# The last residual of a decoder layer: ten of sixteen tiles summed by identity matmuls, another root, and a later wait for the reload

**Profiler page.** How to read it: one execution, slowest core, us unless ns; L and a number is a source line. 1 busy time by engine, 2 the same in 40 slices (tenths; PEclk the granted TensorE clock), 3 DMA queues, 4 the chain that set the end, 5 groups by cost and what they waited for, 6 DMA issues and landing times.

```text
span 1235.7 us, 25937 instructions
## 1 busy us (share of the span) xinstructions
PE 1165.7 (94%) x9153; PEld 1121.5 (91%) x9153; DVE 853.7 (69%) x1495; ACT 540.1 (44%) x769; POOL 162.5 (13%) x109
## 2 busy tenths in 40 slices
PE   8999977988989799999999999999999899999993
PEld 7889967966879699999999999999999899999992
DVE  4779899877447877777777777777776444444445
ACT  7333322434224664555545545455454343434341
POOL 4746765200000400000000000000000000000002
PEclk9999988999899999999999999999999899999997
DMA  8987856735885175555555555555556666666641
GB/s 300 319 262 252 274 182 205 252 121 174 293 290 178 36 241 194 168 181 181 166 188 169 179 182 168 187 170 176 185 166 194 203 182 180 179 185 175 185 138 70
DMA packets 81080, 238.76 MB, mean 193 GB/s; under 512 B 9440, under 2 KB 28992, under 8 KB 78704
## 3 DMA queue, kind: packets, MB, share of 16 engines
q1 hardware_dynamic: 75152, 225.40, 57.2%
q10 hardware_dynamic: 4480, 9.01, 2.2%
q0 software_dynamic: 1408, 3.84, 0.9%
HBM read 231.64 MB, written 24.16 MB: 207 GB/s over the span
## 4 chain that ended last, share of the span: by engine, by line
PE 83%; DVE 11%; DMA 3%; ACT 1%; issue 1%; SPq 0%; DVEq 0%; POOL 0%; ACTq 0%; POOLq 0%
PE bank L1312 26%; PE bank L1313 26%; PE bank L1315 26%; DVE lo L406 1%; DMA cache_ring<-vscr 1%; DVE Ws L976 1%; DVE part L1184 1%; DVE top8s L975 1%; DMA raw<-in_w_in 1%; DMA x<-xscr 1%; DVE mixed L1016 1%; PE bank L1488 1%; PE bank L1523 1%; DVE short L1084 1%; DVE mixed L1022 1%
## 5 line engine op out<-in xcount | busy, mean ns | idle before, releaser
L1312 PE MATMUL bank<-h_hi,hi 128*128 128x266 f32 (+1 forms) x2096 | 606.9, 290 | 18.1 <-DVE kT L1040 7.4
L1315 PE MATMUL bank<-h_hi,lo 128*128 128x266 f32 (+1 forms) x2096 | 604.8, 289 | 0.0
L1313 PE MATMUL bank<-h_lo,hi 128*128 128x266 f32 (+1 forms) x2096 | 604.1, 288 | 0.0
L406 DVE TENSOR_TENSOR lo<-raw,hi 128x1024 fp32r<-128x1024 f32 (+2 forms) x322 | 384.1, 1196 | 210.6 <-ACT hi L398 187.2
L398 ACT ACTIVATE hi<-raw 128x1024 fp32r<-128x1024 f32 (+2 forms) x362 | 373.4, 1034 | 320.8 <-PE bank L1315 267.4
L1312 PEld LDWEIGHTS bank<-h_hi,hi 128*128 128x128 f32 x2096 | 399.5, 191 | 23.6 <-issue 19.3
L1313 PEld LDWEIGHTS bank<-h_lo,hi 128*128 128x128 f32 x2096 | 398.1, 190 | 0.1
L1315 PEld LDWEIGHTS bank<-h_hi,lo 128*128 128x128 f32 x2096 | 397.6, 190 | 0.0
L1312 PE MATMUL bank<-g_hi,hi 128*128 128x264 f32 x704 | 200.3, 285 | 5.7 <-DVE lo L406 5.7
L1313 PE MATMUL bank<-g_lo,hi 128*128 128x264 f32 x704 | 201.2, 286 | 0.0
L1315 PE MATMUL bank<-g_hi,lo 128*128 128x264 f32 x704 | 200.3, 284 | 0.0
(11 more groups left out here) (239 smaller groups left out, 788.9 us busy)
## 6 DMA issues: line engine op xcount, KB each, us to landing
raw<-in_w_up SPq DMA_DIRECT2D x176, 512.0 KB, 3.8
raw<-in_w_in SPq DMA_DIRECT2D x56, 512.0 KB, 5.3
raw<-in_w_down SPq DMA_DIRECT2D x64, 448.0 KB, 3.4
raw<-in_w_o SPq DMA_DIRECT2D x32, 512.0 KB, 4.3
raw<-in_w_down SPq DMA_DIRECT2D x32, 512.0 KB, 3.6
kscr<-in_cache_k SPq DMA_DIRECT2D x64, 128.0 KB
vscr<-in_cache_v SPq DMA_DIRECT2D x64, 128.0 KB
mixed<-kscr SPq DMA_DIRECT2D x8, 512.0 KB, 6.5
```

Of the source, the lines that this page charges most:

```text
L406: ops.tensor_tensor(lo[:, s, 0:width], raw[:, s, 0:width], hi[:, s, 0:width].bitcast(F32), ALU.subtract).then_inc(done, 1)
L1312: mm(out, w_hi, x_hi[:, k, first:], start=(opens and done == 0), stop=False)
L1313: mm(out, w_hi, x_lo[:, k, first:], start=False, stop=False)
L1315: last = mm(out, w_lo, x_hi[:, k, first:], start=False, stop=(closes and done == total))
```

**Starting point.**

| | us |
|---|---|
| median of 3 runs (1235.37 to 1239.82) | 1237.61 |
| the profiled execution's own time | 1237.51 |
| its span, first to last instruction | 1235.7 |
| TensorE matmuls busy | 1165.7 (94% of the span) |
| VectorE / ScalarE / GpSimd busy | 853.7 / 540.1 / 162.5 |
| last weight matmul of the down projection starts | 1213.26 |
| last sum on VectorE ends | 1231.73 |

**Computes.**

```python
def _rmsnorm(x, g):
    xf = x.astype(jnp.float32)
    y = xf * lax.rsqrt(jnp.mean(xf * xf, axis=-1, keepdims=True) + RMS_EPS)
    return (y * g.astype(jnp.float32)).astype(x.dtype)
...
    f, new_conv = _conv_ffn(_rmsnorm(x, g_ffn_pre), conv_buf, w_up, conv_w, conv_b, w_down)
    x = x + _rmsnorm(f, g_ffn_post)
...
    y = jnp.einsum('btf,fd->btd', jax.nn.silu(gate) * val, w_down)
```

**Change tried.**

`Y_PARTS` now holds six tiles, summed on VectorE; `Y_SUMS` holds ten, whose product with the inverse root VectorE makes and whose sum TensorE forms in PSUM: the identity times `x2` and the identity times the product, in fp32, seven banks in turn, copied to `o2` by ScalarE. GpSimd has no part in it. The inverse root is Sqrt on ScalarE, its table loaded by a one-column activation behind the last up tile, then a reciprocal on VectorE and the same Newton step. The last tile's squares go to TensorE directly, without a sum on VectorE, and its Square waits for the matmuls instead of for VectorE's scaling. VectorE's wait for `x2` moves from the start of the down projection to its end. Declarations of semaphores are left out.

```diff
@@ -81,8 +81,9 @@
 T_WOA = T_WOP + 16
 T_UP = T_WOA + 16
 T_DOWN = T_UP + 2 * FT
-Y_PARTS = [(0, 2), (2, 5), (5, 8), (8, 11)]
-Y_POOL = [(11, 13), (13, 16)]
+Y_SUMS = [(0, 2), (2, 4), (4, 7), (7, 10)]
+Y_PARTS = [(10, 13), (13, 16)]
+SUM_BANKS = [2, 3, 4, 5, 6, 0, 1]
 X_PARTS = [0, 2, 4, 8, 12, 16]
 KEEP = 24
 U0, K0, V0, Q0 = 0, 8, 10, 12
@@ -164,6 +165,7 @@
     rms = sb("rms", [P, T])
     var = sb("var", [P, T])
     newton = sb("newton", [P, T])
+    warm = sb("warm", [P, 1])
     sumsq = sb("sumsq", [P, T])
     sq = sb("sq", [P, 2, T])
     idle = sb("idle", [P, 352], F32R)
@@ -553,11 +556,13 @@
                 load_down(i, 0)
                 load_down(i, 1)

-            for done, n, (k0, k1) in ((y_ready, 1, Y_PARTS[0]), (y_ready, 2, Y_PARTS[1]), (y_pool, 1, Y_POOL[0]),
-                                      (y_ready, 3, Y_PARTS[2]), (y_ready, 4, Y_PARTS[3]), (y_pool, 2, Y_POOL[1])):
-                sp.wait_ge(done, n)
+            for k0, k1 in Y_SUMS:
+                sp.wait_ge(y_act, k1)
                 sp.dma_start(a["y"][:, k0:k1, :], o2[:, k0:k1, :]).then_inc(stored, 16)
-            sp.wait_ge(stored, 16 * (4 + len(Y_PARTS) + len(Y_POOL)))
+            for n, (k0, k1) in enumerate(Y_PARTS):
+                sp.wait_ge(y_ready, n + 1)
+                sp.dma_start(a["y"][:, k0:k1, :], o2[:, k0:k1, :]).then_inc(stored, 16)
+            sp.wait_ge(stored, 16 * (4 + len(Y_PARTS) + len(Y_SUMS)))
             sp.wait_ge(u_stored, 16)
             sp.wait_ge(copied, 32)

@@ -591,12 +596,6 @@
             for k in range(KM):
                 pool.wait_ge(o_scaled, k + 1)
                 nc.gpsimd.tensor_tensor(x1[:, k, L:], x1[:, k, L:], part[:, k, L:], ALU.add).then_inc(xt_ready, 1)
-            pool.wait_ge(rms_ready, 4)
-            for n, (k0, k1) in enumerate(Y_POOL):
-                scale_rms(nc.gpsimd, k0, k1).then_inc(o_scaled_pool, 1)
-            for n, (k0, k1) in enumerate(Y_POOL):
-                pool.wait_ge(o_scaled_pool, n + 1)
-                nc.gpsimd.tensor_tensor(o2[:, k0:k1, :], x2[:, k0:k1, :], o2[:, k0:k1, :], ALU.add).then_inc(y_pool, 1)

         @block.scalar
         def _(act_eng):
@@ -811,6 +810,7 @@
                 ffn_pair(2 * i + 2, 0)
             ffn_pair(FT - 1, 1, last=True)
             gated_hi(FT - 1)
+            st.link(nc.scalar.activation(warm[:, :], idle[:, 0:1].bitcast(F32), ACT.Sqrt))
             ae.wait_ge(chunk_used, C_DOWN)
             ae.dma_start(x2[:, :, :], xscr).then_inc(x2_loaded, 16)
             ae.dma_start(a["uplast"], uplast[:, :, :]).then_inc(stored, 16)
@@ -822,7 +822,10 @@
                     if not (tail and t == 1 and j >= 2):
                         hi_chunk(ae, r, cj, down_width(cj))
                 n = 2 * i + t
-                ae.wait_ge(o_ready, KM + n + 1)
+                if tail and t == 1:
+                    ae.wait_ge(chunk_used, 4 * r + C_DOWN + 6 * (t + 1))
+                else:
+                    ae.wait_ge(o_ready, KM + n + 1)
                 ae.wait_ge(sq_used, 3 * KM + n - 2)
                 nc.scalar.activation(sq[:, t, N_META:], bank[(T_DOWN + t) % 2][:, N_META:T], ACT.Square).then_inc(sq_ready, 1)

@@ -831,7 +834,14 @@
                 down_tile(3 * i, i, 1)
             down_tile(3 * (KM // 2 - 1), KM // 2 - 1, 0, tail=True)
             down_tile(3 * (KM // 2 - 1), KM // 2 - 1, 1, tail=True)
-            root(4, N_META)
+            ae.wait_ge(sum_ready, 4)
+            nc.scalar.activation(rms[:, N_META:], misc[:, N_META:T], ACT.Sqrt, scale=1.0 / D_MODEL,
+                                 bias=con[:, EPC:EPC + 1]).then_inc(root_ready, 1)
+            nc.scalar.activation(var[:, N_META:], misc[:, N_META:T], ACT.Identity, scale=1.0 / D_MODEL,
+                                 bias=con[:, EPC:EPC + 1]).then_inc(var_ready, 1)
+            for k in range(Y_SUMS[-1][1]):
+                ae.wait_ge(y_sum_done, k + 1)
+                nc.scalar.activation(o2[:, k, :], bank[SUM_BANKS[k % 7]][:, 0:TG], ACT.Copy).then_inc(y_act, 1)

         @block.vector
         def _(dve):
@@ -1260,8 +1270,6 @@
             ffn_pair(FT - 1, 1, last=True)
             gated(FT - 1, 1)
             st.link(nc.vector.memset(sumsq[:, :], 0.0))
-            dve.wait_ge(x2_loaded, 16)
-
             def down_out(i, t, r, tail=False):
                 for j in range(6):
                     cj = C_DOWN + RING + 6 * t + j
@@ -1269,27 +1277,39 @@
                         lo_chunk(dve, nc.vector, lo_dve, r, cj, down_width(cj))
                 n = 2 * i + t
                 dve.wait_ge(chunk_used, 4 * r + C_DOWN + 6 * (t + 1))
+                if tail and t == 1:
+                    dve.wait_ge(sq_ready, 4 * KM)
                 nc.vector.tensor_scalar(o2[:, bass.ds(n, 1), :], bank[(T_DOWN + t) % 2][:, N_META:T].unsqueeze(1),
                                         par[:, bass.ds(G4 + n, 1)], None, mul).then_inc(o_ready, 1)
-                dve.wait_ge(sq_ready, 3 * KM + n + 1)
-                nc.vector.tensor_tensor(sumsq[:, N_META:], sumsq[:, N_META:], sq[:, t, N_META:], ALU.add).then_inc(sq_used, 1)
-                dve.wait_ge(sq_used, 3 * KM + n)
+                if not (tail and t == 1):
+                    dve.wait_ge(sq_ready, 3 * KM + n + 1)
+                    nc.vector.tensor_tensor(sumsq[:, N_META:], sumsq[:, N_META:], sq[:, t, N_META:],
+                                            ALU.add).then_inc(sq_used, 1)
+                    dve.wait_ge(sq_used, 3 * KM + n)

             with dve.Fori(0, KM // 2 - 1) as i:
                 down_out(i, 0, 3 * i)
                 down_out(i, 1, 3 * i)
             down_out(KM // 2 - 1, 0, 3 * (KM // 2 - 1), tail=True)
             down_out(KM // 2 - 1, 1, 3 * (KM // 2 - 1), tail=True)
-            inv_rms(4, N_META)
-
-            for n in range(len(Y_PARTS) + 1):
-                if n < len(Y_PARTS):
-                    scale_rms(nc.vector, *Y_PARTS[n]).then_inc(o_scaled_dve, 1)
-                if n:
-                    k0, k1 = Y_PARTS[n - 1]
-                    dve.wait_ge(o_scaled_dve, n)
-                    nc.vector.tensor_tensor(o2[:, k0:k1, :], x2[:, k0:k1, :], o2[:, k0:k1, :],
-                                            ALU.add).then_inc(y_ready, 1)
+            dve.wait_ge(o_ready, 2 * KM)
+            r, v, y = rms[:, N_META:], var[:, N_META:], newton[:, N_META:]
+            dve.wait_ge(root_ready, 4)
+            st.link(nc.vector.reciprocal(r, r))
+            dve.wait_ge(var_ready, 4)
+            st.link(nc.vector.scalar_tensor_tensor(y, r, -0.5, r, mul, mul))
+            st.link(nc.vector.tensor_tensor(y, y, v, mul))
+            nc.vector.scalar_tensor_tensor(r, y, 1.5, r, ALU.add, mul).then_inc(rms_ready, 1)
+            dve.wait_ge(rms_ready, 4)
+            for k0, k1 in Y_SUMS:
+                scale_rms(nc.vector, k0, k1).then_inc(y_prod_ready, 1)
+            dve.wait_ge(x2_loaded, 16)
+            for k0, k1 in Y_PARTS:
+                scale_rms(nc.vector, k0, k1).then_inc(o_scaled_dve, 1)
+            for n, (k0, k1) in enumerate(Y_PARTS):
+                dve.wait_ge(o_scaled_dve, n + 1)
+                nc.vector.tensor_tensor(o2[:, k0:k1, :], x2[:, k0:k1, :], o2[:, k0:k1, :],
+                                        ALU.add).then_inc(y_ready, 1)

         @block.tensor
         def _(pe):
@@ -1640,7 +1660,30 @@
             with pe.Fori(1, KM // 2) as i:
                 down_tile(3 * i, i, 0)
                 down_tile(3 * i, i, 1)
-            total(4, 4 * KM - 1, N_META)
+            pe.wait_ge(sq_used, 4 * KM - 2)
+            mm(misc[:, N_META:T], con[:, ONE:ONE + P], sumsq[:, N_META:], start=True, stop=False)
+            ident = con[:, IDN:IDN + P]
+
+            def residual_in(k):
+
+                mm(bank[SUM_BANKS[k % 7]][:, 0:TG], ident, x2[:, k, :], start=True, stop=False)
+
+            pe.wait_ge(x2_loaded, 16)
+            residual_in(0)
+            pe.wait_ge(sq_ready, 4 * KM)
+            mm(misc[:, N_META:T], con[:, ONE:ONE + P], sq[:, 1, N_META:], start=False, stop=True).then_inc(sum_ready, 1)
+            for k in range(1, 5):
+                residual_in(k)
+            pe.wait_ge(o_ready, 2 * KM)
+            residual_in(5)
+            residual_in(6)
+            for n, (k0, k1) in enumerate(Y_SUMS):
+                pe.wait_ge(y_prod_ready, n + 1)
+                for k in range(k0, k1):
+                    if k >= 7:
+                        pe.wait_ge(y_act, k - 6)
+                        residual_in(k)
+                    mm(bank[SUM_BANKS[k % 7]][:, 0:TG], ident, o2[:, k, :], start=False, stop=True).then_inc(y_sum_done, 1)
     ctx.close()


```

More of the change, by code:

```diff
@@ L364, in build_program @@
     xt_ready = sem("xt_ready")
-    y_pool = sem("y_pool")
-    o_scaled_pool = sem("o_scaled_pool")
+    y_prod_ready = sem("y_prod_ready")
+    y_sum_done = sem("y_sum_done")
+    y_act = sem("y_act")
     o_scaled_dve = sem("o_scaled_dve")
```

**Effect.** The kernel now needs 1.1% less time.

| | before | after |
|---|---|---|
| median, us | 1238.31 (4 runs, 1235.37 to 1239.82) | 1224.38 (4 runs, 1222.89 to 1227.59) |
| the profiled execution's own time | 1237.51 | 1227.59 |
| its span | 1235.7 | 1225.7 |
| first weight matmul of the down projection starts | 949.36 | 950.17 |
| from there to the start of the last one | 263.9 | 256.3 |

The kernel became faster: ratio 0.9894, 95% interval 0.9866 to 0.9922, that is 13 us with an interval of 10 to 17 us. The two profiled executions differ by 10.0 us: the down projection gives 7.6, the tail (behind the last weight matmul) 3.2, and the stages ahead of the change, whose code is the same, took 0.8 us more. The profiled execution of after was the longest of its four.

What follows compares the result with a forecast made beforehand. TensorE was taken as the bound everywhere except the down projection's start and the tail. From 1237.6 us, 6.5 for the wait and 5 for the tail came off: 1226 us, range 1222 to 1232.

Steps and rivals of the forecast that it cites:

- The tail: From the last weight matmul to the span's end: 22.2 us falls to 16.2, 6 us gained, of which 5 counted.
- The wait: Start of the down projection: VectorE no longer waits there for the x2 reload, 6.5 of some 7.2 us back.
- The root: Inverse root in the tail: two table loads of 1.28 us leave, a 1.5 us reciprocal joins, done some 1.5 us earlier.
- VectorE's part: Tail behind the root: VectorE's ten products, six more and their sums take 7.2 instead of 12.2 us.
- TensorE level with VectorE: Tail: thirteen fp32 matmuls behind the root at 0.5 us, 6.5 us and a copy, about level with VectorE.
- the way to the other side: Clock drops in the tail, thirteen matmuls take over twice as long, the reload starves the weight stream: 1239 us; slower 0.03.
- The last store: End of the tail: the last store adds 4 us, as before.

**Why the prediction was right in its size, and which of its steps missed.**

The time of 1224.4 us lies beside the forecast of 1226 us. The main cause is VectorE's wait for the reload of `x2`, which no longer stands ahead of the down projection: with that wait alone moved, the down projection fell from 263.9 to 256.4 us, and with it alone put back into the changed kernel it rose to 263.9 us again. The tail, that is what follows the last weight matmul, gave the rest, 3.2 us in the profiled execution.

**The wait: right, a little under.** I expected 6.5 us back of some 7.2 us lost, 5.7 of idle TensorE and 1.5 of low clock behind it. All came back, 7.6 us. The reload did compete with the weights, as feared: ScalarE waited 5.84 us for one chunk. But that wait lay inside the buffered distance to TensorE, which had 43 or 44 matmuls in every 5 us. The Trainium skill ("DMA: Bandwidth & Descriptors", section "Issuing engines are not separate DMA queues") says that transfers of different issuing engines run on the same DMA engines and interleave; the trace agrees: the reload, issued by ScalarE at 956.1 us, took 10.4 us to land, and the four weight chunks that SyncE issued from 959.6 to 963.9 us landed 7.8 to 8.9 us after their issue, where the median from 948 to 990 us is 4.4 us.

**The root: the step that failed.** I let two table loads of 1.28 us leave the chain and had the root done 1.5 us sooner. It is done 0.8 us sooner, 5.2 us behind the last weight matmul instead of 6.0. Only one of the loads stood on the chain, as the timeline of the kernel before shows:

```profile
1214.51 1.28 ACT L634 ACT_TABLE_LOAD   x1
...
1215.81 0.48 ACT L634 ACTIVATE rms<-bank,con 128x264 f32<-128x264 f32 x1
1216.31 1.28 ACT L637 ACT_TABLE_LOAD   x1
...
1219.07 0.43 DVE L892 SCALAR_TENSOR_TENSOR rms<-newton,rms 128x264 f32<-128x264 f32 x1
```

The first load ran from 1214.51 to 1215.79, while the matmul with ones, behind VectorE's sum, ended at 1215.73, so it was hidden. The reciprocal of 264 columns took 1.80 us, where I had set 1.5, and ate what the other load and the Exp had cost: from ScalarE's first step of the root to the Newton step it is 2.42 us after the change and was 2.32 us before. What remains comes ahead of that, from the Square that no longer waits for VectorE and from the last sum of squares made on TensorE: ScalarE begins the root 1.4 us behind the last weight matmul instead of 2.3.

**VectorE's part: right.** I expected 7.2 us for its products and sums instead of 12.2; it took 6.7 us (at 0.93 us for three tiles the 22 products and sums come to 6.8 us, so that 7.2 was set a little high). The reason is GpSimd's absence: with the wait moved, all sixteen tiles on VectorE and no help of TensorE, the tail fell from 22.1 us, with the wait alone moved, to 18.6 us in one execution. The Trainium skill ("SBUF — State Buffer", section "Who interferes with whom") states that a VectorE instruction with two inputs in SBUF contends with a GpSimd instruction that reads SBUF; the trace agrees, 2.35 us beside GpSimd against 0.70 us alone for the sum of two tiles. So the identity matmuls, the new root and their order of stores together gain another 1.4 us at the full clock (17.2 us), and lose 0.3 us where the clock drops (18.9 us). That simpler kernel took 1223.4 us in its one execution, beside 1224.4 us for the change: that the work shared with TensorE pays is not shown.

**TensorE level with VectorE: right at the full clock, missed where it dropped.** I took 0.5 us for each of the thirteen fp32 matmuls behind the root, 6.5 us in all. Back to back one takes 0.45 us, and with the wait put back, in an execution whose clock stayed up, the whole took 6.1 us. In the profiled execution the clock was granted at 0.54 over 3.6 us, one product every 0.88 us, and TensorE ended 7.7 us after it began, 1.8 us behind VectorE; at the full clock the two ended within 0.2 us of each other, as forecast. The drop in the tail was named as part of the way to the other side, but no time for it stood in the sum; it cost 1.7 us of the tail (18.9 against 17.2 us). Why it comes in some executions and not in others stays open.

**The last store: 4 us forecast, 4.8 measured.** I let the last store add 4 us as before. SyncE's queue held VectorE's two finished parts behind the last copy, so three stores of 1.2 MB in all ended the kernel. With the parts stored between the sums, the end came 2.8 us after the last copy.

The tail was thus forecast at 5 us of gain and gave 3.2, the wait at 6.5 and gave 7.6. That the two misses nearly cancel in the total is luck. By these stages the change is worth 10.8 us, and 12.5 where the clock stays up; the medians say 13.9, within the interval of 10 to 17 us. The stages ahead of the change vary more than that difference: in eight traced executions, whose code up to there is the same, the first down matmul starts between 944.6 and 950.2 us.

**What to carry to other kernels.**

Ask of every wait where its data is first used: a reload that is waited for 250 us early stalls the whole chain behind the engine that waits. Moving the wait cost TensorE nothing here, since the buffers ahead of it outlasted the contention. Before work is shared between VectorE and GpSimd, time VectorE alone on all of it; here it did sixteen tiles in less time than eleven beside GpSimd. And in a tail, what is ready must not queue behind what is not: look at the order of the stores, and count only those table loads that end last at their join.

**What the runs showed of the hardware that was not expected.**

- TensorE's granted clock after a short pause is not the same in every execution: behind 1.95 to 1.96 us without a matmul it was 0.54 and 0.55 over some 3.6 us in two executions (1.2 GHz for most of it), and 1.00 (2.4 GHz) in a third with the same code in its tail. What decides it is not shown.
- A VectorE reciprocal of 128 x 264 fp32 took 1.80 us, against 0.43 us for a multiplication of that size, so that it cost more than a table load of 1.28 us.
- Executions of the same code differ by several us: the kernel before ran between 1229.2 and 1241.6 us in 23 runs, and the stages ahead of the change ended 5.6 us apart in eight traced executions. Changes of 1 or 2 us in the tail were readable in the trace's stages, and not in the medians.
